# Weight tiles of a decoder layer loaded as two transfers of 64 partitions instead of one of 128

## The diff under test

The loop of the sync engine issues two transfers for each tile, partitions 0 to 63 and then 64 to 127, on the same queue and the same semaphore, each adding 16. Who waits for a tile waits for 32 more instead of 16 more. Buffers, the order of the tiles, the bytes and everything else stay.

```diff
         def tile_waits(engine, n):
-            engine.wait_ge(tile_in[n % RING], 16 * (n // RING + 1))
+            engine.wait_ge(tile_in[n % RING], 32 * (n // RING + 1))
...
                     sp.wait_ge(tile_used, n - RING + 1)
-                sp.dma_start(ring[n % RING][:], tiles[n]).then_inc(tile_in[n % RING], 16)
+                for rows in (slice(0, P // 2), slice(P // 2, P)):
+                    sp.dma_start(ring[n % RING][rows], tiles[n, rows]).then_inc(tile_in[n % RING], 16)
```

## The computation

```python
h = rmsnorm(x, attn_norm_g)
proj = jnp.einsum('btd,de->bte', h, w_in)            # the tiles k, qu, ckv, v, sgv
...
hid = gelu(jnp.einsum('bngf,gfh->bngh', flat, w1))   # compress(): the tiles cmp
...
x = x + jnp.einsum('btm,md->btd', mix, w_out)        # the tiles out
h = rmsnorm(x, ffn_norm_g)
q = jnp.einsum('btd,dq->btq', h, w_query)            # the tiles query
# top-16 experts of each of 8 heads, then for each token:
a = gelu(jnp.einsum('nd,nkd->nk', hx, expert_u[e])) * ge
y = jnp.einsum('nk,nkd->nd', a, expert_v[e])
```

## Baseline

| | |
|---|---|
| time, median of 3 runs | 435.14 us (434.18 to 435.66) |
| the profiled execution's own time | 436.45 us |
| its span, slowest core (the eight: 428.0 to 434.6) | 434.6 us |
| TensorE busy | 350.6 us, 81% |
| VectorE / ScalarE / GpSimd busy | 43% / 40% / 22% |
| moved by DMA | 142.47 MB, mean 328 GB/s |
| chain that ended last: TensorE / DMA | 44% / 44% |
| chain: transfers of the weight tiles | 28% |

### One profiled run, no edit

One profiled execution on the slowest core, in us unless ns is written; L12 is line 12 of the kernel. 1 busy time (PEld: TensorE's weight loads), 2 busy tenths in 40 slices (PEclk: granted clock), 3 DMA queues, 4 the chain that ended last, 5 costly groups with the idle time before them and its releaser, 6 DMA issues.

```text
span 434.6 us, 7654 instructions; the slowest of 8 cores (428.0 to 434.6 us)
## 1 busy us (share of the span) xinstructions
PE 350.6 (81%) x3228; PEld 234.6 (54%) x3228; DVE 188.1 (43%) x401; ACT 173.7 (40%) x298; POOL 95.3 (22%) x94
## 2 busy tenths in 40 slices
PE   0386999999997999985547757789999999788764
PEld 0364867778876776530212316477866675565500
DVE  3972165588678686310103788978310000000100
ACT  2731053267357784200102113487645654444200
POOL 1200000027700000000000228226454454332000
PEclk9999789999998999867575567699999999989969
DMA  7999999999999999999999999999999999999992
GB/s 227 325 343 343 342 339 345 332 329 340 338 340 336 341 343 336 338 339 331 339 336 342 324 320 333 326 345 338 347 339 333 318 329 341 345 336 330 338 327 120
DMA packets 21543, 142.47 MB, mean 328 GB/s; under 512 B 3563, under 2 KB 3820, under 8 KB 4625
## 3 DMA queue, kind: packets, MB, share of 16 engines
q1 hardware_dynamic: 11996, 83.27, 56.5%
q0 software_dynamic: 9216, 58.64, 39.9%
q10 hardware_dynamic: 298, 0.08, 0.1%
HBM read 150.19 MB, written 0.26 MB: 346 GB/s over the span
## 4 chain that ended last, share of the span: by engine, by line
PE 44%; DMA 44%; DVE 4%; issue 2%; SPq 2%; ACT 2%; another core or an unknown queue 1%; POOL 1%; POOLq 0%; DVEq 0%; ACTq 0%
DMA ring<-in_tiles 28%; PE bank L789 10%; PE bank L476 8%; DMA slot<-in_peer_v,rows_moved 8%; DMA slot<-in_peer_u,rows_once 8%; PE bank L799 5%; PE bank L490 4%; PE bank L462 3%; PE bank L466 3%; PE bank L463 3%; PE bank L871 3%; SPq L431 1%; ACT rowsT L1094 1%; PE bank L699 1%
## 5 line engine op out<-in xcount | busy, mean ns | idle before, releaser
L1094 ACT COPY rowsT<-bank 128x512 f32<-128x512 f32 x128 | 67.2, 599 | 41.1 <-PE bank L789 32.0
L789 PE MATMUL bank<-consts,slot 128*128 128x128 f32 x512 | 67.4, 287 | 12.8 <-DMA slot<-in_peer_u,rows_once 6.4
L789 PEld LDWEIGHTS bank<-consts,slot 128*128 128x128 f32 x512 | 59.0, 147 | 33.6 <-issue 20.2
L462 PE MATMUL bank<-h_hi,w_hi 128*128 128x256 f32 x128 | 38.9, 304 | 22.8 <-DVE ring_lo L1179 22.8
L462 PEld LDWEIGHTS bank<-h_hi,w_hi 128*128 128x128 f32 x128 | 26.0, 203 | 29.6 <-DVE ring_lo L1179 18.7
L1597 DVE TENSOR_TENSOR acted<-acted,own_weight 128x32 f32<-128x32 f32 x32 | 5.2, 210 | 84.2 <-ACT acted L1108 84.1
L490 PE MATMUL bank<-ring,hnT 128*32 128x256 f32 x256 | 27.5, 588 | 16.4 <-DMA ring<-in_tiles 15.7
L923 ACT CAST w_hi<-ring 128x1024 fp32r<-128x1024 f32 x24 | 24.2, 1043 | 36.9 <-DMA ring<-in_tiles 36.0
L1667 POOL DMA_INDIRECT slot<-in_peer_u,rows_once x28 | 31.0, 1108 | 34.2 <-PE bank L789 10.7
L466 PE MATMUL bank<-h_hi,ring_lo 128*128 128x256 f32 x128 | 37.5, 293 | 0.0
L463 PE MATMUL bank<-h_lo,w_hi 128*128 128x256 f32 x128 | 37.5, 293 | 0.0
(11 more groups left out here) (334 smaller groups left out, 554.1 us busy)
## 6 DMA issues: line engine op xcount, KB each, us to landing
ring<-in_tiles SPq DMA_DIRECT2D x76, 1024.0 KB, 28.1
xT<-in_xT SPq DMA_DIRECT2D x4, 512.0 KB, 8.9
small<-in_small SPq DMA_DIRECT2D x1, 922.0 KB, 24.4
slot<-in_peer_u,rows_once POOLq DMA_INDIRECT x28
slot<-in_peer_v,rows_once POOLq DMA_INDIRECT x16
slot<-in_peer_v,rows_moved POOLq DMA_INDIRECT x16
out<-y_rows SPq DMA_DIRECT2D x1, 256.0 KB, 2.0
consts<-in_const SPq DMA_DIRECT2D x1, 193.0 KB, 15.1
```

What stands on the lines that cost most here:

```text
L462: pe.matmul(dst, hi[:, at], h_hi[:, c], start=(c == 0), stop=False)
L789: mm = pe.transpose(bank[:, b, P * (c % 4):P * (c % 4 + 1)], slot[SLOT_OF[n]][:, P * c:P * (c + 1)], eye)
L1094: act.copy(rowsT[:, i % TURNED, 4 * b:4 * (b + 1)].rearrange("p c r -> p (c r)"), bank[:, b])\
```

## Expected

The prediction took the kernel to be bound by its transfers. It added 24 us, a tenth of the tile stream, for writing one half of SBUF at a time, with issues and completion writes hidden: 435 + 24 = 459 us, range 434 to 540.

## On the chip

The edit cost 22.0% of the run time.

The changed kernel takes 531.55 us (median, 527.83 to 535.95), the kernel before 434.66 us beside it: 1.2201 times as long, 95% interval 1.2155 to 1.2248, or 96.9 us more between the medians. The ratio rests on the two of the four runs that count as fast, while the medians are over all four, whose quotient is 1.223. The slowest core of the profiled execution spans 531.5 us.

What follows compares the result with a forecast made beforehand.

Steps and rivals of the forecast that it cites:

- The kernel is bound by transfers: Whole kernel: DMA engines are 90% or more busy after the first slice, so a longer tile stream delays the end about equally.
- The sync engine's 76 further issues and the further completion writes: Tiles' queue: issues run a median of 28.1 us ahead and cost nothing; completion writes on 16 engines cost at most 1.8 us.
- its large term: Tile transfers: all engines write into one half of SBUF at a time; 0 to 236 us, estimated at 24 us.
- a tenth: Tile stream: estimated loss of 24 us out of 236 us, since engines that drift apart write into different halves.
- The strongest rival: Tile stream: reading side sets 340 GB/s, deep queues keep both halves written; no slowdown, 435 us; within 0.3% had chance 0.28.
- The figure of 196 GB/s into partitions 0 to 63: Tile stream: at the skill page's rate the 76 tiles would take 407 us, about 170 more than now.

## Looking back

### Why the prediction was right in its direction and wrong in its size

**The kernel is bound by transfers, so the end moves with the stream of tiles: right for a stream that gets slower.** On the chain the last tile lands 113.6 us later (371.9 instead of 258.3 us), and the end comes 96.9 us later. Two readings behind it were loose. The rate before was 318 to 347 GB/s in slices 2 to 39, not 320 to 347. And the chain before had four long transfers of tiles, not three; the one left out is

```profile
192.71 28.13 DMA ring<-in_tiles
```

None of the four lies between 41.7 and 152.8 us, where TensorE holds most of the chain.

**The sync engine's 76 further issues and the further completion writes cost nothing, or 1.8 us at most: right in what it came to.** (The 1.8 us came from a share that the page rounds to 0.1%; within the rounding it could be 0.9 to 2.7 us.) Splitting each tile into its even and its odd partitions, with just as many issues, completion writes and packets, gave 437.65 us against 437.96 us for the kernel before (ratio 0.9983 to 1.0022, that is -0.7 to +1.0 us). In the changed kernel an issue takes a median of 1.71 us and 10% of the chain is put down to issues of tiles, but with even and odd partitions the same 152 issues take a median of 0.66 us. So the longer issues go with a queue that drains slowly, and their number is not the cause.

**The main cause: each transfer fills only partitions 0 to 63, or only 64 to 127, so that one half of SBUF is written at a time, and the rate falls from some 339 to 233 GB/s** (core 3, 12 to 260 us of the kernel before, 12 to 345 us of the changed one). The prediction named this mechanism as its large term. Two runs isolate which partitions go together as the cause. The same number of transfers with the same packets, but even and odd partitions: no loss. As few and as large transfers as in the kernel before, but each of one half of the partitions (the halves of two tiles in one transfer): 577.27 us against 443.03 us, at 212 to 221 GB/s from the fifth to the 25th of 40 slices on core 3, while its control with whole tiles in pairs took 445.69 us. It is neither the number nor the size of the transfers, nor that they have 64 partitions, but that the 64 lie in one half. That the limit is on the side that writes SBUF is argued, not isolated: row p of a tile in HBM goes to partition p in all these kernels, so a transfer of one half also reads one half of the tile's bytes, 512 KB in a piece. For the writing side speaks the size of the rate. Pairs of halves ran at 218 GB/s (core 3, 12 to 260 us), about half of the 419 and 421 GB/s that a core reached in its fastest slices of the changed kernel, and well above half of the 339 GB/s at which whole tiles came. The Trainium skill ("SBUF — State Buffer", "Door 1: The DMA port swizzle") says that partitions 0 to 63 reach only 8 of the 16 ports through which transfers reach SBUF, and puts the limit of those 8 at about 218 GB/s. The trace of the pairs of halves, with 212 to 221 GB/s, agrees.

**The size of that term: wrong, and this is the step that failed.** The prediction had bounds of 0 and 236 us for the tiles and took a tenth, 24 us, because engines that drift apart would write to different halves. Measured were 96.9 us at the end, and 113.6 us at the last tile. Two things in the term were off. The upper bound took half of the 340 GB/s, 170, but with one half written for 1 MB at a time the rate was 218. An estimate from that: the 79.7 MB of the tiles take 366 us at 218 GB/s and 234 us at 340, so the whole loss is 131 us and not 236. The run with pairs of halves lies 131.6 us above its control (577.27 - 445.69). And most of it stayed: of the 131.6 us the changed kernel kept 96.9, or 74%, where the prediction left a tenth of its bound. The guess of how much comes back is the larger error. The rate does recover, but slowly and unevenly, and no run shows that a drift of the engines is what does it. The rates of four cores of the changed kernel, in 40 slices each (cores 0, 3, 5 and 7, spans of 474.7, 531.5, 498.9 and 509.7 us):

```profile
GB/s 205 224 224 241 229 231 231 233 231 233 235 237 262 324 342 305 342 358 319 325 324 350 338 346 322 343 382 361 333 331 342 350 333 328 331 327 345 345 344 105
GB/s 202 212 243 219 224 227 225 225 227 227 228 229 230 230 231 230 235 237 240 241 243 243 247 244 242 239 255 286 419 356 337 335 329 337 334 340 334 401 421 205
GB/s 202 221 223 214 244 244 243 241 248 251 257 250 236 236 237 241 241 242 250 269 312 333 362 342 365 250 356 376 350 334 348 342 342 324 336 317 352 342 335 130
GB/s 217 236 237 240 273 274 284 281 287 292 251 240 253 263 267 265 258 254 257 246 246 246 240 239 244 273 339 345 336 343 343 340 340 306 333 343 346 343 331 130
```

In the second to tenth slices the first three lie between 212 and 251 GB/s. Core 0 leaves that after some 150 us and runs at over 300, core 5 after some 240 us; core 3 stays below 256 for 27 slices, to 359 us, and its last tile lands at 371.9. Core 7 climbs to 292 in its tenth slice and is back at 240 two slices later, so the recovery can be lost again. The time is that of the slowest core, so the chip's time takes the core that recovers least: 531.5 us, where the fastest core needed 474.7. Even core 0 was 42.7 us above its 432.0 us of the kernel before, so a tenth was too little for every core, and most of all for the worst of eight. Which core is the worst is not fixed: in the four executions it was core 3, 7, 2 and 0, and core 0 spanned 474.7 us in one and 528.0 us in another.

**The strongest rival, that the reading side alone sets the rate and deep queues keep both halves written: false here.** The queue was deep (a median of 40.4 us from issue to landing, against 3.1 us for one tile at the old rate) and the rate was still 212 GB/s in the second slice. The depth didn't mix the halves. With 64 even or 64 odd partitions in each transfer the outcome of this rival, no slowdown, is what was measured (1.0002).

**The figure of 196 GB/s into partitions 0 to 63** (the same section of the Trainium skill) gave an estimate of about 170 us more; the changed kernel took 96.9 us more, at rates of 212 to 255 GB/s on the slowest core up to its 27th slice. The measurement decides: the figure was too pessimistic for a long stream, and the tenth far too hopeful. The Trainium skill ("SBUF — State Buffer", "Can I just issue two DMAs to hit both halves?") says that only one transfer that spans all 128 partitions reaches all the ports. The measurement narrows this: two transfers of 64 partitions each, the even and the odd ones, each reaching from one end of SBUF to the other, ran at the full rate, ratio 1.0002.

**What stays open.** Whether the limit lies in writing one half of SBUF or in reading one half of a tile's bytes: a kernel whose tiles lie in HBM with lower and upper rows interleaved, and are still written by halves, was not run. That the engines run in step, and what lets some cores out of it, was not shown either. An extra 256 KB on eight rows ahead of the tiles, meant to set half of the engines off, left the time at 1.215 times that of the kernel before, in its one run. Nor is it shown why turns between the halves every 256 KB, in transfers of 32 partitions, still cost 15% (505.1 us against 437.96) when even and odd partitions cost nothing; that both halves are inside each transfer seems to matter, but this was not isolated.

### What to carry to other kernels

If a stream of transfers bounds the kernel, a split of its tiles should leave both halves of the partitions in every transfer: by even and odd partitions here it was free (1.0002), by lower and upper half it cost 22%, by columns 2.6%. When the DMA share is 1.0 in both traces (here at 339 and at 233 GB/s), read the GB/s beside it and the mean time of a packet (0.328 and 0.439 us): share alone cannot tell a full stream from a choked one. Price a limit by its own rate, 218 GB/s here, and not by a fraction of the rate that another limit sets. And where cores recover unevenly, price a loss by the worst core.

### What the runs showed of the hardware that was not expected

- The 340 GB/s of the kernel before is not a core's own ceiling. Core 3 of the changed kernel has slices of 419, 401 and 421 GB/s; the last two run from 492 to 518 us, when two of the other cores had ended (spans of 474.7 and 490.4 us) and the other five were ending (498.9 to 517.9 us). That a core reads faster when others are slowed or done fits this, but was not isolated, and the 419, at 372 to 385 us, comes when none had ended. With quarters by turns (four transfers of 32 partitions a tile, the halves in turn) core 1 held 338 to 386 GB/s for most of its tiles and ended at 414.8 us, earlier than in any run of the kernel before on the same chip (425.8 to 429.1 us for core 1), while its slowest fellow needed 502.9. Its rates in 40 slices:

```profile
GB/s 173 250 291 225 359 338 351 350 345 378 380 365 367 374 386 360 367 367 363 363 356 352 350 297 382 373 359 374 374 342 397 327 338 343 332 341 336 337 308 146
```

- Tiles halved by columns (two transfers of 128 partitions x 4 KB) ran at 320 to 336 GB/s over most of the stage of the tiles and had only 18.4 us from issue to landing, where the kernel before has 28.1 us and the even and odd halves 26.0 us. Both this and the 2.6% go with the 22,940 packets of the queue, where the even and odd halves have 13,212; which of the two, smaller packets or less in flight, makes the loss was not tried.
